# VectorE makes the low halves of the dense layer's weights, and the RWKV tiles' score products go in head pairs

## The edit

Three things are in the diff. The words "gMLP v first" in the change's name have nothing in it: the kernel before already takes the gMLP's v columns first.

1. Dense layer. GpSimd no longer makes any low half of gate/up or down. DVE makes that of the first gate/up chunk in a new `out_e_vector`, between the third and fourth chunk of the residual before; those of chunks 1 to 21 at the head of each body of `gu_vector`, and the first of down in its last body; the others in a new `down_vector`, each ahead of a residual chunk. ScalarE makes the first high half of down in the last body of `gu_scalar`, ahead of the last silu, and the others in `down_scalar`.
2. `residual_vector` is unrolled (`residual_chunk` with constant chunk numbers) instead of a hardware loop, for the output projections too.
3. RWKV tiles. s1 goes bank by bank with the two head groups alternating; it is counted after two and after four banks. DVE's six operations per head group are cut into A0, A1, ET (step m1) and MT, NT, G (new step n1). PE's squares wait for m1 and are counted for themselves (new step sq); the rest of s2 waits for n1. ScalarE copies the squares behind sq.

```diff
     def residual_vector(dve, g0, n, tiles, layer, gate):
-        by_four(dve, n, body)
+        for c in range(n):
+            residual_chunk(dve, g0, c, tiles, layer, gate)
         dve.drain().then_inc(x_ready, 1)
...
         for h in range(2):
             m, b = mats[h], 4 * h
-            dve.wait_ge(r_pe, P_.at(f"s1{h}", i))
+            dve.wait_ge(r_pe, P_.at("s10", i))
             masked(m["A0"], b, "low16")
             masked(m["A1"], b + 1, "up16")
             masked(m["ET"], b + 1, "up32off")
+            dve.drain().then_inc(r_dve, 1)
+        for h in range(2):
+            m, b = mats[h], 4 * h
+            dve.wait_ge(r_pe, P_.at("s11", i))
             masked(m["MT"], b + 2, "up32")
             masked(m["NT"], b + 3, "up32incl")
-            dve.drain()
...
-        for s, pairs in (("s2", (("A2", 0), ("A3", 1))), ("s3", (("A0", 0), ("A1", 1))),
+        for s, pairs in (("sq", (("A2", 0), ("A3", 1))), ("s3", (("A0", 0), ("A1", 1))),
...
-            four(b, lambda k: (head(stQ, h, k), head(stB, h, k)))
-            four(b + 1, lambda k: (head(stB, h, k), head(stQ, h, k)))
-            four(b + 2, lambda k: (head(stK, h, k), head(stQ, h, k)))
-            four(b + 3, lambda k: (head(stK, h, k), head(stR, h, k))).then_inc(r_pe, 1)
+        for b, lhs, rhs in ((0, stQ, stB), (1, stB, stQ), (2, stK, stQ), (3, stK, stR)):
+            for k in range(4):
+                for h in range(2):
+                    last = mm_(ps[:, 4 * h + b, k * P:k * P + P], head(lhs, h, k), head(rhs, h, k),
+                               start=True, stop=True)
+            if b % 2:
+                last.then_inc(r_pe, 1)
...
             four(b, lambda k: (A1(k), A0(k)))
-            four(b + 1, lambda k: (A0(k), A1(k)))
+            four(b + 1, lambda k: (A0(k), A1(k))).then_inc(r_pe, 1)
+        for h in range(2):
+            b = 4 * h
+            pe.wait_ge(r_dve, D_.at(f"n1{h}", i))
...
     def gu_scalar(act):
-            if not (isinstance(c, int) and c == N_GU - 1):
+            if isinstance(c, int) and c == N_GU - 1:
+                split_hi(act, act_copy, G_DN, S_DN, 0, 0, 0, FT, P)
+            else:
...
     def gu_vector(dve):
+            if isinstance(c, int) and c == N_GU - 1:
+                split_lo(dve, G_DN, S_DN, 0, 0, 0, FT, P)
+            else:
+                c1, k1 = c + 1, k + 1
+                split_lo(dve, G_GU, S_GU, c1, k1, i, 2 * KT, P)
...
+    def out_e_vector(dve):
+        for c in range(N_OUT_E):
+            residual_chunk(dve, G_OUT_E, c, 2, 0, G1)
+            if c == N_OUT_E - 2:
+                split_lo(dve, G_GU, S_GU, 0, 0, 0, 2 * KT, P)
+        dve.drain().then_inc(x_ready, 1)
+
+    def down_scalar(act):
+        for c in range(1, N_DN):
+            split_hi(act, act_copy, G_DN, S_DN, c, c, 0, FT, P)
+
+    def down_vector(dve):
+        for c in range(N_DN):
+            if c < N_DN - 1:
+                split_lo(dve, G_DN, S_DN, c + 1, c + 1, 0, FT, P)
+            residual_chunk(dve, G_DN, c, 1, 0, G2)
+        dve.drain().then_inc(x_ready, 1)
...
-        split_lo_all(pool, G_GU, S_GU, N_GU, 2 * KT, P)
-        split_lo_all(pool, G_DN, S_DN, N_DN, FT, P)
```

More of the change, by code:

```diff
@@ L498, in columns_split, with residual_chunk @@
         by_four(pe, n, body)
-    def residual_vector(dve, g0, n, tiles, layer, gate):
-        def body(c, k, i):
-            dve.drain()
-            wait_done(dve, g0, c)
-            for t in range(tiles):
-                if t:
-                    dve.drain()
-                residual_tile(dve, ps[:, pbank(g0, k) + t:pbank(g0, k) + t + 1, :], layer, gate,
-                              c * tiles + t, chunk_read if t == tiles - 1 else None)
-        by_four(dve, n, body)
+    def residual_chunk(dve, g0, c, tiles, layer, gate):
+        dve.drain()
+        wait_done(dve, g0, c)
+        for t in range(tiles):
+            if t:
+                dve.drain()
+            residual_tile(dve, ps[:, pbank(g0, c) + t:pbank(g0, c) + t + 1, :], layer, gate,
+                          c * tiles + t, chunk_read if t == tiles - 1 else None)
+    def residual_vector(dve, g0, n, tiles, layer, gate):
+        for c in range(n):
+            residual_chunk(dve, g0, c, tiles, layer, gate)
         dve.drain().then_inc(x_ready, 1)
@@ L1075, in rwkv_prep_vector @@
         mod_vector(dve, 7)
-    PER = ["turn"] + [f"{x}{h}" for x in ("s1", "s2", "s3", "s4", "s5", "s6", "s7", "s8")
+    PER = ["turn"] + [f"{x}{h}" for x in ("s1", "sq", "s2", "s3", "s4", "s5", "s6", "s7", "s8")
                       for h in range(2)]
     PER += ["yr", "wc0", "wc1", "y0", "wc2", "y1", "wc3", "y2", "y3"]
-    DVR = ["prod"] + [f"m1{h}" for h in range(2)] + [f"qx{h}" for h in range(2)]
+    DVR = ["prod"] + [f"{x}{h}" for x in ("m1", "n1", "qx") for h in range(2)]
     DVR += [f"g{n}{h}" for n in (1, 2, 3) for h in range(2)] + [f"zf{h}" for h in range(2)]
@@ L1280, in mat @@
             return lambda k: m[:, k * P:k * P + P]
-        for h in range(2):
-            b = 4 * h
-            if h == 0:
-                pe.wait_ge(r_act, A_.at("tok", i))
-            four(b, lambda k: (head(stQ, h, k), head(stB, h, k)))
-            four(b + 1, lambda k: (head(stB, h, k), head(stQ, h, k)))
-            four(b + 2, lambda k: (head(stK, h, k), head(stQ, h, k)))
-            four(b + 3, lambda k: (head(stK, h, k), head(stR, h, k))).then_inc(r_pe, 1)
+        pe.wait_ge(r_act, A_.at("tok", i))
+        for b, lhs, rhs in ((0, stQ, stB), (1, stB, stQ), (2, stK, stQ), (3, stK, stR)):
[5 more added lines that the diff above has]
+                last.then_inc(r_pe, 1)
         for h in range(2):
@@ L1291, in rtile_tensor @@
             pe.wait_ge(r_dve, D_.at(f"m1{h}", i))
-            A0, A1, MT = mat(h, "A0"), mat(h, "A1"), mat(h, "MT")
+            A0, A1 = mat(h, "A0"), mat(h, "A1")
             four(b, lambda k: (A1(k), A0(k)))
-            four(b + 1, lambda k: (A0(k), A1(k)))
+            four(b + 1, lambda k: (A0(k), A1(k))).then_inc(r_pe, 1)
+        for h in range(2):
+            b = 4 * h
+            pe.wait_ge(r_dve, D_.at(f"n1{h}", i))
+            MT = mat(h, "MT")
             four(b + 2, lambda k: (head(stB, h, k), head(stR, h, k)))
@@ L2275, in _ @@
         gu_scalar(act)
-        split_hi_all(act, G_DN, S_DN, N_DN, FT, P)
+        down_scalar(act)
         norm_scalar(act, 2)
@@ L2323, in _ @@
         rwkv_vector(dve)
-        residual_vector(dve, G_OUT_E, N_OUT_E, 2, 0, G1)
+        out_e_vector(dve)
         norm_vector(dve, 1, 0, SC2, SH2, 12)
         gu_vector(dve)
-        residual_vector(dve, G_DN, N_DN, 1, 0, G2)
+        down_vector(dve)
         norm_vector(dve, 2, 1, SC1, SH1, 12)
```

## What the kernel has to compute

```python
def step(s, inp):                                    # RWKV-7, for each head and token
    r_t, w_t, k_t, v_t, kk_t, a_t = inp
    sa = jnp.einsum('nhvk,nhk->nhv', s, kk_t)
    s = (s * w_t[:, :, None, :] - sa[..., None] * (kk_t * a_t)[:, :, None, :]
         + v_t[..., None] * k_t[:, :, None, :])
    return s, jnp.einsum('nhvk,nhk->nhv', s, r_t)
...
def _swiglu(h, w_gate, w_up, w_down):
    return (jax.nn.silu(h @ w_gate) * (h @ w_up)) @ w_down
```

## Baseline

| | us |
|---|---|
| median of 3 runs | 1937.87 (1937.05 to 1940.0) |
| the profiled run, its device time | 1937.17 |
| its span, first to last instruction | 1935.3 |
| PE busy | 1624.8 (84%) |
| PE weight loads busy | 1449.7 (75%) |
| DVE / ACT / POOL busy | 750.4 / 451.7 / 254.7 |
| mean granted PE clock (share of full) | 0.885 |

### Profiler output for the unedited kernel

How to read it: one execution, slowest core, us unless ns; L and a number is a source line. 1 busy time by engine, 2 the same in 40 slices (tenths; PEclk the granted TensorE clock), 3 DMA queues, 4 the chain that set the end, 5 groups by cost and what they waited for, 6 DMA issues and landing times.

```text
span 1935.3 us, 31768 instructions
## 1 busy us (share of the span) xinstructions
PE 1624.8 (84%) x12493; PEld 1449.7 (75%) x12493; DVE 750.4 (39%) x1385; ACT 451.7 (23%) x621; POOL 254.7 (13%) x133
## 2 busy tenths in 40 slices
PE   3895589586977967799896899867999999999994
PEld 1893344285966845799795899856999999999993
DVE  3446534434544352211103556232434424333343
ACT  2112323221102210333222143211213312221321
POOL 2002024000000000466554000320000000000000
PEclk8897789676867769899898899887999999999997
DMA  8345789402021022243333333321676686686772
GB/s 313 131 150 184 278 295 393 165 1 88 0 87 63 25 111 87 89 146 134 141 142 135 101 131 120 105 70 46 248 264 227 245 287 221 241 298 212 258 250 92
DMA packets 51834, 318.18 MB, mean 164 GB/s; under 512 B 6384, under 2 KB 6528, under 8 KB 19712
## 3 DMA queue, kind: packets, MB, share of 16 engines
q1 hardware_dynamic: 44640, 289.91, 41.9%
q0 software_dynamic: 7136, 27.47, 3.9%
HBM read 312.97 MB, written 4.39 MB: 164 GB/s over the span
## 4 chain that ended last, share of the span: by engine, by line
PE 68%; issue 10%; DVE 10%; POOL 4%; ACT 3%; DVEq 2%; DMA 2%; ACTq 0%; POOLq 0%; SPq 0%
PE ps L315 25%; PE ps L2000 17%; PE ps L1275 7%; PE ps L1974 4%; POOL wsplit L294 4%; PE ps L1983 2%; PE ps L335 2%; PE ps L383 1%; PE ps L608 1%; DVE hT L424 1%; PE ps L1265 1%; PE ps L799 1%; PE ps L838 1%; DVE hT L404 1%; DMA arena<-in_cache_v 1%
## 5 line engine op out<-in xcount | busy, mean ns | idle before, releaser
L315 PE MATMUL ps<-hx_hi,wsplit 128*128 128x320 f32 x1376 | 310.5, 313 | 41.7 <-DVE hx_lo L440 32.4
L2000 PE MATMUL ps<-arena,ring 128*128 128x128 f32 x2816 | 322.7, 276 | 6.2 <-ACTq L2066 4.9
L2000 PEld LDWEIGHTS ps<-arena,ring 128*128 128x128 f32 x2816 | 319.6, 193 | 11.0 <-ACT arena L2064 6.3
L315 PEld LDWEIGHTS ps<-hx_hi,wsplit 128*128 128x128 f32 x1376 | 233.2, 190 | 45.9 <-issue 42.6
L294 POOL TENSOR_TENSOR wsplit<-ring,wsplit 128x2048 fp32r<-128x2048 f32 (+1 forms) x40 | 200.0, 5002 | 298.3 <-ACT wsplit L304 298.3
L315 PE MATMUL ps<-hx_lo,wsplit 128*128 128x320 f32 x688 | 214.0, 311 | 0.0
L1275 PE MATMUL ps<-arena 128*128 128x128 f32 (+1 forms) x960 | 141.8, 324 | 9.6 <-ACT arena L1232 8.9
L1275 PEld LDWEIGHTS ps<-arena 128*128 128x128 f32 (+1 forms) x960 | 137.3, 234 | 15.0 <-ACT arena L1232 10.5
L2095 DVE TENSOR_TENSOR arena<-arena,ps 128x128 f32<-128x128 f32 x88 | 25.3, 287 | 290.0 <-ACT arena L2051 290.0
L304 ACT ACTIVATE wsplit<-ring 128x2048 fp32r<-128x2048 f32 (+1 forms) x50 | 100.6, 2016 | 153.3 <-PE ps L315 113.2
L315 PEld LDWEIGHTS ps<-hx_lo,wsplit 128*128 128x128 f32 x688 | 130.6, 190 | 0.0
(11 more groups left out here) (329 smaller groups left out, 2238.7 us busy)
## 6 DMA issues: line engine op xcount, KB each, us to landing
ring<-in_exp_gu SPq DMA_DIRECT2D x91, 1024.0 KB, 4.9
ring<-in_w_mod SPq DMA_DIRECT2D x48, 1024.0 KB, 8.2
ring<-in_exp_down SPq DMA_DIRECT2D x32, 1408.0 KB, 7.8
ring<-in_ffn_gu SPq DMA_DIRECT2D x22, 1024.0 KB, 4.9
arena<-in_cache_v POOLq DMA_DIRECT2D x64, 256.0 KB, 5.7
arena<-in_cache_k SPq DMA_DIRECT2D x64, 256.0 KB, 5.7
ring<-in_w_in_o SPq DMA_DIRECT2D x16, 1024.0 KB, 4.9
ring<-in_w_in_e SPq DMA_DIRECT2D x13, 1024.0 KB, 4.9
```

The source lines that it names most:

```text
L315: mm = nc.tensor.matmul(out, u, v, start=first and p == 0, stop=last and p == 2)
L2000: mm = nc.tensor.matmul(ps[:, j % 2, gu * CAP:gu * CAP + CAP], w[:, gu * KT + q, :], xg[:, q, :], start=q == 0, stop=q == KT - 1)
```

## A guess before measuring

PE bounds the kernel, with holes in gate/up from GpSimd's low halves and low clock in the tile heads. 1937.17 less 20.5 (dense) and 36 (tiles) gives 1880.7, forecast 1881, range 1876 to 1896.

## Measured

Change in run time: -2.8%.

| | before | after |
|---|---|---|
| median, us | 1937.46 (4 runs, 1933.89 to 1940.0) | 1882.68 (4 runs, 1881.01 to 1883.57) |
| span of the profiled run, us | 1935.3 | 1880.5 |
| PE busy, us | 1624.8 | 1586.5 |
| DVE / ACT / POOL busy, us | 750.4 / 451.7 / 254.7 | 824.6 / 451.6 / 103.2 |
| mean granted PE clock | 0.885 | 0.897 |

The ratio of after to before is 0.9716, with a 95% interval of 0.9704 to 0.9729: 55 us less. The forecast was 1881.

What follows compares the result with a forecast made beforehand.

Steps and rivals of the forecast that it cites:

- Gate/up: Dense layer: with low halves on DVE, PE runs gate/up unhindered, 7.08 us a chunk; 11 us saved, bounds 8.4 and 12.
- The step to down: Dense layer, between gate/up and down: PE starts about 2.1 us after its end instead of 9.3; 7.2 us saved.
- the clock would stay up: Start of down: after only 2.1 us idle PE's clock may stay at full; 1.9 us saved, bounds 0 and 1.9.
- The residual: Unrolled residual loop behind down and the odd output projection loses DVE's small gaps; 0.4 us together, 0 to 0.6.
- The heads: RWKV tiles, first score product to end of s2: 23.0 us becomes 13.9 in the first; four tiles save 36, ends 25 and 38.
- the second starts at full clock: Second RWKV tile: its head begins at full clock and ends at about 12 us, saving 9.6.
- The factor of a pair: Score products of both head groups run side by side: 64 records take 6.6 us instead of 13.2 at low clock.
- From there on every wait and product is as before: RWKV tiles behind the end of s2: nothing changes, so no time is gained or lost there.
- A: Tiles: pairs overlap, but the clock rises late or weight loads cost; 25 instead of 36 saved, 1894 us; chance 0.16.
- B: Tiles: products of the two groups run one behind the other, 1 us a tile left; 1913 us; chance 0.07.
- C: Dense layer: DVE's subtraction misses its slot and gate/up stays as it is; 1892 us; chance 0.04.
- D: Dense layer: DVE is slowed beside other engines' reads, 3.9 times as beside GpSimd; 2050 us; chance 0.02.

Runs made afterwards that it cites:

- the tile part alone: The kernel before with only the RWKV tiles as changed, dense layer as before: 1903.82 us, ratio 0.9825.
- GpSimd's low halves with the early half: Changed tiles, dense low halves kept on GpSimd as before, but ScalarE makes down's first high half during the last gate/up chunk: 1898.01 us, ratio 0.9806.
- the late half: The changed kernel with down's first high and low half made after the last silu again, not during the last gate/up chunk: 1887.85 us, ratio 0.9747.
- no-pairs run: The changed kernel with each bank's score products in head-group order, no longer alternating, waits as changed: 1888.25 us, ratio 0.9737.
- pairs, old waits: The changed kernel with score products alternating, but DVE's six operations and PE's one wait per head group as before: 1918.39 us, ratio 0.9889.
- GpSimd kept busy: The changed kernel plus 50 useless GpSimd subtractions of 768 columns from the start of gate/up: 1910.78 us, ratio 0.9871.
- the 64-row filling: Alternating score products with the old waits, plus 12 useless 64-row products and four repeated ones on PE while DVE masks: 1897.22 us, ratio 0.9798.

## Review

### Why the prediction was right

**Gate/up.** 11 predicted, 11.45 measured, PE without a wait, chunks 7.04 us apart. The order in DVE's queue did what the prediction said. The plain waits that the prediction names as its lower bound (8.4) are three quarters of it; the 2.8 us in PE's busy time came in through the pace of 7.08 us a chunk, without a cause given for them.

**The step to down.** 7.2 predicted, 6.9 measured: the gap is 2.34, not 2.1, since behind DVE's last subtraction (905.35 + 0.49 = 905.84) its drain and signal take 0.36. The clock stayed at 1.00 and down's products took 77.69 us for 79.38, 1.7 less, where 1.9 was assumed. Three kernels show how near the edge this was: with a gap of 6.18 us, with 3.00, and with one of 2.37 too, down began at 0.50. That the clock would stay up was the better guess, and partly luck.

**The residual.** 0.4 predicted for two places. Behind down alone, the time from PE's last product (1038.51, 983.89) to the end of the last addition fell from 1.54 to 1.12 us, 0.4. It is 1.54 in the kernels with the hardware loop (before, the tile part alone, GpSimd's low halves with the early half) and 1.12 in all ten with the unrolled one. Behind the odd output projection it wasn't read.

**The heads.** 36 predicted, 35.6 measured; this is closer than the terms deserve, by luck. The tiles saved 9.0, 7.7, 8.7 and 10.2, where 9.1, 9.6, 8.9 and 8.8 stood. The term that failed is "the second starts at full clock": it was taken over from the trace of before, where PE's clock was up at that point, but that clock depends on what PE did up to then, and that had moved by 11 us. In after the second began at 0.50 and the fourth at 1.00, and other kernels with the same tiles show yet other patterns (the first warm at 12.48 us in the tile part alone, 13.5 to 14.8 with the late half). Only the sum is stable, at 53 to 56.5 us, which the prediction's range takes in.

The time within a head was right (first mask 3.64 for 3.8, the twelve operations done at 11.4 for 11.5, end 14.0 for 13.9), but one assumption was off and hidden: the clock rose at 3.2, not 4.5, and little came of it, as behind the first mask PE has three masks to wait for and then 8.41 us of full-clock work. (With the late half of down it rose at 5.8 in the second head, and that head took 14.6 us.)

The factor of a pair is full: 30 records in the first 3.20 us of a head, 0.107 us each, where one row group alone has one every 0.213. The Trainium skill (TensorE: Matmul & The Clock Gate, "Measured speedup vs the span model") has 3.07 for four row tiles; the same share of the ideal gives 1.54 for two, an estimate from that page, and the measured 2.0 decides against it.

**What the sum left out.** "From there on every wait and product is as before" was wrong by 2.1 us. Windows of after and, below, of before: from the end of s2 to the next head, the first two tiles.
```profile
410.19:471.49 61.30, 45.72 (x595) 40.33 (x594) 28.31 (x64) 12.52 (x23) 0.00 (x0) 0.72 0.18 70
485.40:546.20 60.80, 45.78 (x595) 40.35 (x594) 28.68 (x65) 10.29 (x22) 0.00 (x0) 0.72 0.18 69
```
```profile
419.71:479.72 60.01, 44.01 (x595) 39.31 (x594) 28.30 (x64) 13.61 (x25) 0.00 (x0) 0.77 0.19 71
501.30:561.01 59.71, 44.19 (x594) 39.24 (x593) 28.69 (x65) 11.37 (x24) 0.00 (x0) 0.76 0.18 70
```
The same records, at a mean clock of 0.72 for 0.77 or 0.76. In the first tile the clock fell 23.4 us after s2 in after and stayed low for 23.9, and in before it fell after 24.3 and stayed for 20.5. The tiles' net gain is so 33.5. The total came out near the forecast because 0.9 us from other stages, half of it chance, and 0.45 in gate/up stand against it.

**The rivals.** A was wrong in both halves: the clock rose early, and the alternation costs no weight loads. B didn't occur, and its price of 1913 stands untested: the no-pairs run took 1888, but PE overlaps products there at each change of row group, and the new waits with that overlap were worth 6.8 us a tile where B, with none, gave 1. What the waits bring with no overlap whatever wasn't tried. C and D didn't occur.

**Two expectations missed with both theories, by one step.** Both kept a number of one trace and not what it depends on: the clock of a head without idle time in "pairs, old waits", and the earlier trace rows's factor 3.9, taken beside operations of GpSimd of 5.8 us, in "GpSimd kept busy", where they were 2.39 us long. A third, for the early half of down beside GpSimd, counted on the clock's 1.9 us and got none of it.

### What to carry over

When DVE must post-process what PE makes, cut the signals so that its first operation can start after the first banks, and ask at each wait how long PE will stand idle: here 3.9 us of it wiped out a stage that had been halved. Before giving a stage a gain from the clock, see which state PE enters it in, and take that as unknown if anything ahead of it moves; a few useless products in a short gap are cheap to try (1.7 of 2.2 idle us filled before each of four heads gave 4.5 in all). Take an engine's work to DVE only together with what runs beside it: beside GpSimd each of DVE's operations with all inputs in SBUF took 0.4 to 1.5 us more. And ask whether a half can be made sooner before asking which engine makes it: 6.3 of the 8.6 us at the step to down were that.

### What was not expected of the hardware

- The clock stayed at 0.50 for 20.48 us after an idle time of 3.9 us, though PE was back at work 1.1 us after it fell; in the third and fourth tiles of the same kernel, after the same idle time, it was at 1.00 again after 3.4 and 13.7 us. In the third PE was back 0.7 us before the clock fell, but in the fourth 1.2 us after, as in the first two. What decides between them wasn't found.
- Products of one row group didn't raise the clock in 9.7 to 13.2 us (before, all four tiles; in the second it was at 1.00 at the start and at 0.50 from 1.9 us to 15.5 us with PE busy throughout), but held it for 3.6 us when it was up (the 64-row filling).
- A gap of 2.34 to 2.37 us ahead of down left the clock at 1.00 in eight kernels and not in a ninth.
- At a change of row group PE runs about five records of the new group beside the old one's last without any alternation in the program; seven changes per head were worth two thirds of the full overlap.
- Filling 1.7 of 2.2 idle us brought the clock's rise 3.6 to 5.0 us forward in three heads.
